# FFN stages 2 and 4: two of the last four columns in block form for token blocks 2 and 3

**Trace summary.** How to read it: one execution, slowest core, us unless ns; L and a number is a source line. 1 busy time by engine, 2 the same in 40 slices (tenths; PEclk the granted TensorE clock), 3 DMA queues, 4 the chain that set the end, 5 groups by cost and what they waited for, 6 DMA issues and landing times.

```text
span 2601.9 us, 34538 instructions; the slowest of 8 cores (2590.3 to 2601.9 us)
## 1 busy us (share of the span) xinstructions
PE 2460.5 (95%) x13153; PEld 1162.6 (45%) x13307; DVE 1635.2 (63%) x2828; ACT 1118.7 (43%) x1782; POOL 468.3 (18%) x758
## 2 busy tenths in 40 slices
PE   7999999879899999999999998999988999999997
PEld 2444444334344444444444444555555544444443
DVE  2655565698856555668655566766666455655566
ACT  4232124599941231252213215377777742212225
POOL 0300000144413000041300003522223202100000
PEclk8999999999999999999999999999999999999998
DMA  7331234300033321204223124402112701322203
GB/s 180 48 54 29 41 49 63 52 1 1 1 49 61 53 35 31 41 15 122 46 45 57 20 70 146 128 21 42 29 38 50 179 1 25 53 45 49 43 7 130
DMA packets 63716, 139.92 MB, mean 54 GB/s; under 512 B 7744, under 2 KB 18368, under 8 KB 62400
## 3 DMA queue, kind: packets, MB, share of 16 engines
q0 software_dynamic: 33296, 86.00, 20.2%
q1 hardware_dynamic: 30256, 51.70, 6.0%
HBM read 193.25 MB, written 20.97 MB: 82 GB/s over the span
## 4 chain that ended last, share of the span: by engine, by line
PE 74%; ACT 11%; DVE 9%; issue 3%; POOL 2%; DMA 1%; DVEq 0%; SPq 0%; ACTq 0%; POOLq 0%
PE ps L1084 74%; ACT R L1300 8%; DVE R L1487 5%; DVE R L1490 3%; ACT L1300 2%; POOL R L1905 1%; POOL R L1815 1%; DMA R<-ffn_w_in 1%; DMA R<-xT 1%; ACT ps L1300 1%; DVE ps L1490 0%; DVE R L1483 0%; DMA R<-wv_pairs 0%; DVE EC L1746 0%; ACT EC L1300 0%
## 5 line engine op out<-in xcount | busy, mean ns | idle before, releaser
L1084 PE MATMUL ps<-R 128*128 128x512 f16 (+6 forms) x12824 | 2410.3, 349 | 112.2 <-DVE R L1487 48.2
L1084 PEld LDWEIGHTS ps<-R 128*128 128x128 bf16 (+2 forms) x12960 | 1133.1, 98 | 1372.0 <-issue 117.5
L1300 ACT ACTIVATE R<-ps 128x512 f32<-128x512 f32 (+6 forms) x925 | 609.9, 690 | 851.1 <-PE ps L1084 840.5
L1487 DVE SCALAR_TENSOR_TENSOR R<-ps,R 128x512 f32<-128x512 f32 (+1 forms) x680 | 458.2, 683 | 192.0 <-PE ps L1084 183.6
L1490 DVE TENSOR_TENSOR R<-R 128x512 f16<-128x512 f16 (+2 forms) x538 | 310.9, 594 | 208.6 <-ACT R L1300 204.7
L1490 DVE TENSOR_TENSOR R<-ps,R 128x512 f32<-128x512 f32 x288 | 192.1, 688 | 273.0 <-PE ps L1084 273.0
L1300 ACT ACTIVATE ps<-ps 128x512 f32<-128x512 f32 x128 | 74.5, 582 | 496.6 <-PE ps L1084 496.6
L1490 DVE TENSOR_TENSOR R<-R,ps 128x512 bf16<-128x512 f32 x224 | 152.9, 682 | 191.8 <-ACT R L1300 190.9
L1785 POOL DMA_DIRECT2D R<-ffn_w_in x88 | 47.3, 538 | 1206.6 <-PE ps L1084 1176.7
L1300 ACT ACTIVATE R<-R 128x512 bf16<-128x512 f32 (+2 forms) x357 | 202.3, 612 | 88.9 <-DVE R L1487 66.0
L1487 DVE SCALAR_TENSOR_TENSOR R<-R,EC 128x512 f16<-128x512 f32 (+4 forms) x392 | 221.3, 624 | 28.9 <-ACT R L1300 27.8
(11 more groups left out here) (41 smaller groups left out, 340.6 us busy)
## 6 DMA issues: line engine op xcount, KB each, us to landing
R<-ffn_w_in POOLq DMA_DIRECT2D x88, 512.0 KB, 6.1
R<-ffn_w_out POOLq DMA_DIRECT2D x88, 256.0 KB, 8.6
h_spill<-R SPq DMA_DIRECT2D x4, 2048.0 KB, 10.6
R<-h_spill SPq DMA_DIRECT2D x4, 2048.0 KB, 25.5
R<-R SPq DMA_DIRECT2D x224, 32.0 KB, 1.8
R<-xT SPq DMA_DIRECT2D x3, 2048.0 KB, 10.8
outT<-R SPq DMA_DIRECT2D x6, 1024.0 KB, 4.2
R<-rg_w_in POOLq DMA_DIRECT2D x2, 2048.0 KB, 24.5
```

The lines of the kernel that those rows point to most:

```text
L1084: return q.go(e.matmul(out, lhsT, rhs, start=first, stop=final, skip_group_check=shared))
L1300: return q.go(e.activation(out, in_, func, bias=bias, scale=scale))
L1487: return q.go(e.scalar_tensor_tensor(out, in0, s, in1, op0, op1))
```

**Old kernel.**

| what | value |
|---|---|
| time, median of 3 runs | 2603.95 us |
| the profiled execution | 2603.41 us, span 2601.9 us |
| spans of the cores | 2590.3 to 2601.9 us |
| PE busy | 2460.5 us, 95% |
| DVE busy | 1635.2 us, 63% |
| ACT busy | 1118.7 us, 43% |
| POOL busy | 468.3 us, 18% |
| the chain that ended last | PE 74%, ACT 11%, DVE 9%, issue 3%, POOL 2%, DMA 1% |

**Task.**

```python
def swiglu_ffn(u, w_in, w_out):
    gate, up = jnp.split(u @ w_in, 2, axis=-1)
    return (jax.nn.silu(gate) * up) @ w_out
...
    for l in range(DEPTH):                      # DEPTH = 2
        if l == N_A_LAYERS:
            k1, k2, v = shared_kv(h, kv_norm, w_kv, cos, sin)
        h = h + 0.5 * swiglu_ffn(rmsnorm(h, ffn1_norm[l]), ffn1_w_in[l], ffn1_w_out[l])
        u = rmsnorm(h, mix_norm[l])
...
        h = h + 0.5 * swiglu_ffn(rmsnorm(h, ffn2_norm[l]), ffn2_w_in[l], ffn2_w_out[l])
    return rmsnorm(h, final_norm)
```

**Change tried.** In stages 2 and 4 columns 18 and 19 are made in block form for token blocks 2 and 3 as well, in the order (18, 0), (18, 1), (19, 0), (19, 1), (20, 0), (21, 0). The plain columns 18 and 19 of blocks 2 and 3 leave `ffn_end`. What is left of it is: column 20 of block 2 in the tail of the block form, `out(0)`, column 21 of block 2, `out(1)`, `out(2)`, column 20 of block 3, column 21 of block 3, and then the last down block (in stage 2 behind the first column of stage 3). The waits that named the plain columns name the block products instead.

```diff
@@ -117,8 +117,10 @@
+END7 = (1, 3)
 UNITS = {s: ([(m, 1) for m in FGROUPS[0]] if s in HEAD7 else []) + [(m, q) for grp in FGROUPS[1:LAST] for m in grp for q in (0, 1)]
-         + [(m, 0) for m in FGROUPS[LAST]] for s in range(4)}
+         + ([(m, q) for m in FGROUPS[LAST][:2] for q in (0, 1)] if s in END7 else [(m, 0) for m in FGROUPS[LAST][:2]])
+         + [(m, 0) for m in FGROUPS[LAST][2:]] for s in range(4)}
@@ -370,25 +372,30 @@
-    for st in seven_units(s, [(m, 0) for m in grp], ready, [("up", s, grp[0], 2)]):
+    if s in END7:
+        end = grp[2:]
+    for st in seven_units(s, [u for u in UNITS[s] if u[0] in grp], ready, [("up", s, grp[2 if s in END7 else 0], 2)]):
         yield st
...
-    yield "up", s, grp[1], 2
+    if s not in END7:
+        yield "up", s, grp[1], 2
     for st in out(0):
         yield st
-    yield "up", s, grp[2], 2
+    yield "up", s, grp[3 if s in END7 else 2], 2
...
     for st in out(1):
         yield st
-    yield "up", s, grp[3], 2
+    if s not in END7:
+        yield "up", s, grp[3], 2
     for st in n2(k, 0, 0, 4):
         yield st
     yield "nm", k, 1, 5, 7
-    yield "up", s, end[0], 3
+    if s not in END7:
+        yield "up", s, end[0], 3
     for st in n2(k, 0, 4, 8):
         yield st
...
     for st in out(2):
         yield st
-    yield "up", s, end[1], 3
+    yield "up", s, end[0 if s in END7 else 1], 3
     for st in n2(k, 1, 0, 4):
         yield st
...
-    yield "up", s, end[2], 3
+    if s not in END7:
+        yield "up", s, end[2], 3
     for st in n2(k, 1, 4, 8):
         yield st
...
-    yield "up", s, end[3], 3
+    yield "up", s, end[1 if s in END7 else 3], 3
@@ -1502,7 +1510,9 @@
-                            q.wait_all(up, [(old, m, tb) for m in FGROUPS[LAST]])
+                            q.wait_all(up, [(old, m, tb) for m in FGROUPS[LAST] if (m, 1) not in UNITS[old]])
+                            if old in END7:
+                                q.wait_ge(prod, (old, FGROUPS[LAST][1], 1, 4))
@@ -1771,7 +1783,10 @@
                         elif s == 2:
-                            q.wait_ge(up, (1, m + 20 if m < 2 else m + 16, NTB - 1))
+                            if m < 2 or 1 not in END7:
+                                q.wait_ge(up, (1, m + 20 if m < 2 else m + 16, NTB - 1))
+                            else:
+                                q.wait_ge(prod, (1, m + 16, 1, 4))
```

More of the change, by code:

```diff
@@ L1524, in vector @@
                     _, tb, c = st
-                    q.wait_all(up, [(1, m, NTB - 1) for m in FGROUPS[LAST]])
+                    q.wait_all(up, [(1, m, NTB - 1) for m in FGROUPS[LAST] if (m, 1) not in UNITS[1]])
+                    if 1 in END7:
+                        q.wait_ge(prod, (1, FGROUPS[LAST][1], 1, 4))
                     stt(XC[:, tb, c, :], HT0[:, c, ts(tb)], cv("kv_norm", c), root(3, tb), ALU.mult, ALU.mult).then_inc(*normed.up((3, tb, "kv_norm", c)))
@@ L1559, in vector @@
                     elif m - 2 >= UNITS[s][0][0]:
-                        q.wait_ge(prod, (s, m - 2, 1 if m - 2 < FGROUPS[LAST][0] else 0, 3))
+                        q.wait_ge(prod, (s, m - 2, int((m - 2, 1) in UNITS[s]), 3))
                     a, b, op = ((A21, A22, ALU.add), (SX[:, 0, :, :], A11, ALU.subtract), (A11, A21, ALU.subtract), (A12, SX[:, 1, :, :], ALU.subtract))[i]
```

**Outcome.** Run time went up by 1.2%.

The changed kernel takes 2636.69 us (median of 4 runs, 2634.84 to 2639.30) beside 2605.49 us for the kernel before (median of 4 runs): ratio 1.012, 95% interval 1.0105 to 1.0136, so it is about 31 us slower.

The account below looks back on a forecast made before the run. TensorE was taken as the bound, without gaps until the last group's down products, with three chains beside it. Stage 2's +6.3 us and stage 4's +1.7 us gave +8 us: 2612 us, range 2604 to 2619.

Parts of the forecast that it names:

- the term for the granted clock: Stalls of over 5 us may lower the granted clock for a while, adding a few us; not in the +8.
- The lost cover: Stage 2, third down block: waits for block 1's sum, ending 5.6 us after the second; two columns covered this before.
- 8.6 + 0.4 us: Stage 2: 8.6 us paid ahead, plus some 0.4 us where the first down block meets an unfinished tile.
- a gain of 2.7 us: Stage 2, behind the second down block: stage 3's borrowed column ends near 29.3 us instead of 32.
- 6.3: Stage 2's whole cost in us: 8.6 ahead and some 0.4 at the first down block, less 2.7 gained.
- The wait of the third down block: Stage 4: eight normed tiles delay VectorE's additions for the third block, a stall of about 2.4 us instead of 1.6.
- the last column's tile: Stage 4: comes 23.1 us after the second down block instead of 30.4.
- +1.7 us: Stage 4's whole cost: -7.3 + 8.6 + 0.4 us.
- the strongest way to 2601 us: Chains start earlier than counted, partly under the longer block stretch; then most of the 3.5 us saving arrives: 2601 us.

Follow-up runs that it names:

- the first measurement: The whole change against the kernel before, 4 runs: 2636.69 us beside 2605.49 us, ratio 1.012.
- the execution of 2702 us: One execution of the unaltered changed kernel on the third chip, outside the counts of low pairs: 2702 us.

**Why the prediction was wrong.**

**Slower was right, its size was not.** I had forecast +8 us, 2612 us, with 2604 to 2619 as the range. Measured were 2636.7 us, +31. The step that failed is the term for the granted clock: I had named it as "a few us" behind a long wait and left it out of the +8, and it measured about 22 us.

**The main cause is a clock of 0.81 on a pair of cores.** Call a pair low when its mean clock over the whole kernel is 0.978 or less. Without a low pair, the changed kernel takes 2611.9 to 2617.4 us (3 runs beside a kernel before at 2603.7, also without one): +11 us, inside the range of the forecast, by the products moved ahead of the chains and the new waits. With one it takes 2635 to 2639 us, about 22 us more, and all runs of the first measurement had one. In the profiled execution four cores were at 0.81 or below from 1172 to 1332 us; core 2 finished 618 products between 1180 and 1340 us where core 7 finished 728. I had said that waits of over 5 us may lower the clock for a while and add a few microseconds. That fits the stretch at half speed that follows the wait (47 products in 12.9 us instead of 10.2), and this stretch cost nothing that shows in the end: with the wait filled and the clock kept up, the kernel took 2611.8 to 2618.0 us, the same as without a low pair. The second, longer state behind it had no term.

**What brings it.** The change alone in stage 4 had a ratio of 0.9998, alone in stage 2 of 1.0115, so it is stage 2. With 38 products of constants in the 6.5 us wait of stage 2, the whole change had no low pair in 5 runs, where the change in stage 2 alone had one in 3 of 3 on the same chip. So the long wait is part of the cause, and the block products alone are not the cause. The wait is not enough either: with the same 6.5 us wait but the old products, none of 6 runs had a low pair. What else is needed is not shown. With the order of the change and only plain columns, 6 of 9 runs had a low pair, where the whole change had 4 of 7 and the kernel before 5 of 16 on the same chip. That points to the order, with its further waits of 1.4 to 1.8 and 1.2 to 4.0 us behind the long one, and not to the block form, but the counts are small and the place of the fall is unknown in these runs. With the further waits filled a low pair came in 0 of 7 runs on one chip and 1 of 5 on another, that one with its fall at 53 to 207 us. It is a matter of chance in any case: the kernel before has a low pair in 7 of 40 runs, and in one execution of the changed kernel no core fell to 0.81 behind the waits of stage 2, while two of them fell at 2173 us. Why a pair falls in one run and not in the next wasn't settled.

**The lost cover was right.** I had forecast that the sum for block 1 would leave TensorE waiting 5.6 us between the second and third down blocks of stage 2. It waited 6.49 to 6.50 us on every core. The 0.9 us more is GpSimd's sum, 9.53 us instead of 8.57, since VectorE now makes its eight normed tiles beside it; the sum for block 0, with no tiles beside it, took 8.55 us.

**The sum of stage 2, on core 0.** Ahead of the end of the second down block I had put 8.6 + 0.4 us; it moved from 1141.1 to 1150.7, +9.6. From there to stage 3's first column I had put a gain of 2.7 us (28.5 to 25.8 up to that column's start); it went from 28.5 to 28.2, a gain of 0.3. The second term mis-sized is that gain. The longer wait, the half speed of the third down block, and the weights of stage 3, issued at 1171.7 and there only at 1178.95 (7.2 us where 6.4 was), took it. On the cores that come early to this point it was a small loss: 25.2 us before (cores 1, 2 and 4), 26.0 to 26.3 now (cores 1, 3, 4, 6 and 7). So up to there stage 2 cost 9.3 us on core 0, where I had put 6.3.

**Stage 4 was right within its noise.** The wait of the third down block was put at 2.4 us instead of 1.6 and was 2.20, behind a new one of 0.76 for ScalarE; the last column's tile was put at 23.1 us behind the second down block and came at 23.2. The stage's whole cost was put at +1.7 us; the ratio of 0.9998 (0.9981 to 1.0015) with the change in stage 4 alone holds that and zero.

**The way to a faster kernel did not come.** I had named as the strongest way to 2601 us that the chains might start earlier, under the longer block stretch. They did not, since each begins with a down block's additions, and those stand behind it: the end of the second down block of stage 2 came 9.6 us later, as 40 more products stand ahead of it.

**What to carry to other kernels.**

Work that TensorE does between two stages of a slower chain is cover, not only load: before taking products away, read from the timeline which wait they hide, and take them where nothing waits. Here 16 products (3.5 us) were saved, and the kernel became 11 us longer without a low pair and some 33 us longer with one. A forecast of a new TensorE wait of several microseconds on all cores needs a term for the clock behind it, read core by core and over several runs, as one pair of slow cores is the time of the kernel.

**What the runs showed of the hardware.**

- There is a third level beside 1.2 and 2.4 GHz: a granted clock of 0.81, on pairs of cores (2 and 3, 4 and 5 in the profiled run), while the other cores of both dies stay at 1.00. It lasted 160 us on cores 2 to 5 (1172 to 1332 us), 160 us on cores 2 and 3 with the change in stage 2 alone (1174 to 1334), 154 us on cores 0 and 1 with the later waits filled (53 to 207), and over 600 us on cores 6 and 7 in the execution of 2702 us.
- The Trainium skill, "TensorE: Matmul & The Clock Gate", section "Seeing it yourself", describes a peak-current limiter that takes a whole die to 13/16 of the clock, 81.2%, once three of its cores run dense matmuls, and holds it while the load lasts. The level agrees with this trace (0.81). The rest differs here: only two cores of a die fall (in the execution of 2702 us the other two of the same die fell at another time), and core 2 is back at 1.00 from 1340 to 1400 us with 278 products in 60 us, as dense as before; the measurement decides.
- A wait of 6.50 us on TensorE is followed by a stretch at 0.5 on every core, and one of 3.27 us was on core 0 (0.63 over the next 4 us). The latter stands behind a half-speed stretch already, and the two waits of 1.48 us on core 7 had none (1.00). A shorter wait can have one as well: in the kernel before, behind a wait of 2.19 to 2.20 us, the clock is at 0.50 for some 3 us on cores 1, 2 and 4 (52 products in 13.08 us), and stays at 1.00 on cores 3, 5 and 7 (11.40 us).
- Eight normed tiles in one run took 8.93 us on VectorE beside GpSimd's sum, which itself took 9.53 us; four of them without it took 2.73 us, so eight would take 5.5. The Trainium skill, "SBUF — State Buffer", section "SBUF: two separate sides", says that VectorE with two SBUF inputs and a GpSimd operation that reads SBUF hold a shared pair of ports in turn, and that the other is blocked meanwhile. Both became longer here, as that has it.
- In three of the four pairs, one core waits 1.3 to 1.8 us longer ahead of stage 3's first column than the other (3.27, 3.01 and 2.93 us on cores 0, 2 and 5, 1.49, 1.42 and 1.68 on 1, 3 and 4); cores 6 and 7 wait 1.39 and 1.48 us.
